# TensorE's loop over the six middle feed-forward chunks written out as straight code

### What does this kernel compute?

```python
x = x + rmsnorm(m @ w_out, g_mix_post)
h = rmsnorm(x, g_ffn_pre)
z = jnp.square(jax.nn.relu(h @ w_ff1))
return x + rmsnorm(z @ w_ff2, g_ffn_post)
```

### Which lines change?

TensorE's `Fori` becomes a Python `for`, so the six chunks stand one after the other in its code, and every count that it waits for is a constant. The loops of the other four engines stay as they were.

```diff
@@ -1156,7 +1156,7 @@
                     product(cb, more, idx, 1)
 
             chunk(0, 0, 0)
-            with pe.Fori(0, 2) as i:
+            for i in range(2):
                 for j in range(3):
                     chunk(1 + j, i, i * 3 + (1 + j))
             chunk(NCHUNK - 1, 0, NCHUNK - 1)
```

### Where does the old version spend its time?

How to read it: one execution, slowest core, us unless ns; L and a number is a source line. 1 busy time by engine, 2 the same in 40 slices (tenths; PEclk the granted TensorE clock), 3 DMA queues, 4 the chain that set the end, 5 groups by cost and what they waited for, 6 DMA issues and landing times.

```text
span 1929.7 us, 27718 instructions
## 1 busy us (share of the span) xinstructions
PE 1899.3 (98%) x10426; PEld 1750.7 (91%) x10426; DVE 1087.6 (56%) x1455; ACT 769.1 (40%) x1048; POOL 255.3 (13%) x306
## 2 busy tenths in 40 slices
PE   8999999999999999999999999999999999999997
PEld 8999999989999998887989889899798898998985
DVE  5664444443333424447684765856847758568556
ACT  4444434343322323335543443534434435344333
POOL 1463233220010102000010000100100001001001
PEclk8999999999999999999999999999999999999999
DMA  7458888855443436434494573673945836738531
GB/s 208 120 137 191 189 195 149 191 137 137 124 130 125 128 129 220 158 127 142 144 229 162 141 216 115 153 214 87 239 143 129 225 121 144 216 89 227 188 142 66
DMA packets 222988, 305.18 MB, mean 158 GB/s; under 512 B 16337, under 2 KB 139441, under 8 KB 221200
## 3 DMA queue, kind: packets, MB, share of 16 engines
q1 hardware_dynamic: 195056, 235.98, 42.0%
q0 software_dynamic: 27808, 67.55, 15.4%
HBM read 278.52 MB, written 10.23 MB: 150 GB/s over the span
## 4 chain that ended last, share of the span: by engine, by line
PE 95%; DVE 3%; issue 0%; ACT 0%; DMA 0%; DVEq 0%; SPq 0%; ACTq 0%
PE ps L617 19%; PE ps L619 19%; PE ps L618 19%; PE ps L1090 7%; PE ps L1091 7%; PE ps L1092 7%; PE ps L644 4%; PE ps L643 4%; PE ps L645 4%; DVE w_lo L2232 1%; PE ps L797 1%; PE ps L863 0%; PE ps L814 0%; DVE acc_a L2299 0%; PE ps L785 0%
## 5 line engine op out<-in xcount | busy, mean ns | idle before, releaser
L617 PE MATMUL ps<-ht_hi,w_hi 128*128 128x384 f32 x2000 | 675.8, 338 | 6.9 <-DVE ht_lo L1728 3.4
L619 PE MATMUL ps<-ht_hi,w_lo 128*128 128x384 f32 x2000 | 670.0, 335 | 0.0
L618 PE MATMUL ps<-ht_lo,w_hi 128*128 128x384 f32 x2000 | 669.7, 335 | 0.0
L1683 DVE TENSOR_TENSOR w_lo<-w_raw,w_hi 128x1024 fp32r<-128x1024 f32 x181 | 232.9, 1291 | 342.0 <-ACT w_hi L1175 341.8
L617 PEld LDWEIGHTS ps<-ht_hi,w_hi 128*128 128x128 f32 x2000 | 376.6, 188 | 9.4 <-issue 5.3
L618 PEld LDWEIGHTS ps<-ht_lo,w_hi 128*128 128x128 f32 x2000 | 376.5, 188 | 0.5
L619 PEld LDWEIGHTS ps<-ht_hi,w_lo 128*128 128x128 f32 x2000 | 376.4, 188 | 0.0
L1175 ACT CAST w_hi<-w_raw 128x1024 fp32r<-128x1024 f32 x181 | 189.8, 1053 | 281.9 <-PE ps L619 221.0
L2232 DVE TENSOR_TENSOR w_lo<-w_raw,w_hi 128x1024 fp32r<-128x1024 f32 x170 | 207.0, 1222 | 150.9 <-ACT w_hi L1590 150.6
L1590 ACT CAST w_hi<-w_raw 128x1024 fp32r<-128x1024 f32 x170 | 178.9, 1053 | 248.0 <-PE ps L619 136.0
L2232 DVE TENSOR_TENSOR w_lo<-x_raw,w_hi 128x1024 fp32r<-128x1024 f32 x159 | 193.7, 1221 | 113.9 <-ACT w_hi L1590 109.0
(11 more groups left out here) (321 smaller groups left out, 1933.6 us busy)
## 6 DMA issues: line engine op xcount, KB each, us to landing
w_raw<-in_w_ff_dram SPq DMA_DIRECT2D x136, 512.0 KB, 5.7
w_raw<-in_w_in_dram SPq DMA_DIRECT2D x130, 512.0 KB, 7.8
x_raw<-in_w_ff_dram SPq DMA_DIRECT2D x120, 512.0 KB, 6.0
w_raw<-in_w_out_dram SPq DMA_DIRECT2D x32, 512.0 KB, 4.0
kc<-in_cache_k_dram POOLq DMA_DIRECT2D x8, 1024.0 KB, 12.5
vc<-in_cache_v_dram POOLq DMA_DIRECT2D x8, 1024.0 KB, 13.3
w_raw<-in_w_attn_up_dram SPq DMA_DIRECT2D x16, 512.0 KB, 3.5
w_raw<-in_w_ff_dram POOLq DMA_DIRECT2D x14, 512.0 KB, 6.7
```

Of the source, the lines that this page charges most:

```text
L617: pe.matmul(out, wh[:, k, cols], x_hi[:, kk, :], start=(kk == 0), stop=False)
L618: pe.matmul(out, wh[:, k, cols], x_lo[:, kk, :], start=False, stop=False)
L619: last = pe.matmul(out, wl[:, k, cols], x_hi[:, kk, :], start=False, stop=(kk == k_last))
L1683: nc.vector.tensor_tensor(w_lo[:, u % RING, :], w_raw[:, u % RAWS, :], f32(w_hi[:, u % RING, :]), ALU.subtract).then_inc(lo_ready, 1)
```

### What were the times without the change?

| what | value |
|---|---|
| median of three runs | 1931.35 us (1930.48 to 1931.4) |
| the profiled execution's own time | 1931.3 us |
| its span in the profile | 1929.7 us |
| TensorE matmuls busy | 1899.3 us, 98% of the span, 10426 instructions |
| VectorE, ScalarE, GpSimd busy | 1087.6 us (56%), 769.1 us (40%), 255.3 us (13%) |
| chain that ended last | TensorE 95%, VectorE 3% |
| granted TensorE clock, mean | 0.994 |

### What happened to the run time?

New time over old: 1.0069, so slower.

The changed kernel takes 1944.31 us (median of four runs, 1941.95 to 1946.65) against 1930.91 us before: a ratio of 1.0069, with a 95% interval of 1.0058 to 1.0081. It is slower by 13.4 us.

What follows compares the result with a forecast made beforehand. The prediction took TensorE to bound the kernel and subtracted the jump's 2.89 us idle and 1.81 us slower matmuls, rounded to 4.7 us: 1931.35 - 4.7 = 1926.6 us, with a range of 1925.5 to 1929.4 us.

Steps and rivals of the forecast that it cites:

- TensorE sets the end, so what interrupts it costs almost one for one.: Feed-forward stage: TensorE busy 98% of the span, last-ending chain 95% TensorE, so interruptions set the end almost one for one.
- Without the jump TensorE gains 4.7 us: 2.89 us of idle time and 1.81 us at a lower granted clock.: Middle chunk behind the jump back: 132.63 against 127.90 us; 2.89 us idle plus 1.81 us slower matmuls, 4.70 us together.
- Constants in place of registers give nothing more.: TensorE's wait counts in the middle chunks: no further gain, since the chunk in the loop already runs without gaps.
- The jumps of ScalarE and VectorE stay hidden, with 0.7 us to spare.: Chunk behind the jump: their 4.95 and 4.91 us idle stay hidden; third weight unit ready 1403.56 us, needed near 1404.27.
- The way to no gain that was feared: Third weight unit: VectorE about 1.7 us later, TensorE idles 1 us, loses 1.81 us again: 1929.4 us; within 0.2%: 0.21.
- The change acts on this one interruption, so 1931.35 - 4.7 = 1926.6 us.: Whole kernel: only the jump between middle chunks changes, its full 4.7 us gain arrives; faster by over 0.2%: 0.76.

Runs made afterwards that it cites:

- the hint: The argument `hint_back_edge=True` given to TensorE's loop in the kernel before, loop kept, no code written out: 1925.86 us, ratio 0.9973.

### Why was the prediction wrong?

The main cause: with a longer TensorE program the transfers of the kernel's first 450 us landed later, the loads of the weights `w_in` above all, and TensorE waited for them before it reached the changed code. With the loop kept and 3,810 never-executed instructions put behind TensorE's last matmul, the kernel took 1949.66 us against 1930.98 us; all that the engines run differently there is a register move and a branch behind TensorE's last matmul. In the changed kernel the loads of 512 KB issued between 100 and 150 us took a median of 26.0 us in place of 18.3 us, and TensorE came to the first middle chunk 18.1 us later: 15.0 us were lost by 204 us, behind such loads, and 3.1 us near 431 us, behind a late load of the attention bias.

- *TensorE sets the end, so what interrupts it costs almost one for one.* Right, and it cut both ways: late transfers stopped TensorE between 140 and 200 us and again near 431 us, and that delay came out at the end (18.1 - 4.6 = 13.5 us, with spans 13.3 us apart).
- *Without the jump TensorE gains 4.7 us: 2.89 us of idle time and 1.81 us at a lower granted clock.* Right: the six middle chunks went from 772.2 to 767.6 us, 4.6 us less. With the loop kept and only the hint given, the kernel took 1925.86 us, 5.1 us under its kernel before, and the chunk behind the jump 127.93 us in place of 132.63. The idle 2.89 us at the jump went with the hint; no run shows what TensorE does in them.
- *Constants in place of registers give nothing more.* Right: a middle chunk took 127.90 us before and 127.92 us after.
- *The jumps of ScalarE and VectorE stay hidden, with 0.7 us to spare.* Right: the third weight unit of the chunk behind the jump, the first that is not converted ahead, was ready near 1421.7 us and needed at 1422.44 us. The way to no gain that was feared, a wait at that unit, did not come about.
- *The change acts on this one interruption, so 1931.35 - 4.7 = 1926.6 us.* This is the step that failed. The sum had no term for the 3,814 instructions that the written-out loop adds to TensorE's program; the prediction left them at nothing without a reason. The term was +18.1 us, in a part of the kernel whose code is the same.

Writing the loop out gained the 4.6 us of the jump and lost 18.1 us ahead of the loop, almost four times as much.

What stays open is how the length acts. It is not the engine's running of the code, since unexecuted code does the same; not the total of all programs, since 3,810 instructions on SyncE left the time at 1930.3 us; and not in proportion, since 768 on TensorE already cost 13 us (1944.42 against 1931.39 us). Which transfers are late goes with the program: the two programs of almost the same length (the changed one, and the one with the loop and unexecuted code) have nearly the same slow stretches, and other lengths have others. With the written-out loop and the 3,810 unexecuted instructions together, TensorE came 21.8 us late and waited 20.5 us of it at once, behind the attention bias on GpSimd's queue and not behind a load of `w_in`. The author's guess, that the length decides where code and tensors come to lie in memory and that the loads of `w_in` depend on it, was not shown: SyncE's code might then be expected to count as well, which it did not; the trace shows no addresses, and no run moved a tensor by itself.

### What carries over to other kernels?

Before a loop is written out, price the jump from the trace (here 4.7 us) and look for a way to remove it that adds no code: the loop's hint gave the whole gain (1925.86 us) with one instruction more. When a change alters the length of a program, compare the parts that it does not touch first, by the time at which the changed part begins; and before a difference is put down to what the code does, run the old code at the new length with instructions that never execute. This kernel's TensorE idled 1.2 us between 100 and 200 us while the loads of `w_in` took 18.3 us (median), and 11.3 us when they took 26.0 us; it lost up to 1% by such a shift (1949.66 us against 1930.98 us), so a small change to one like it has to be measured whole.

### What did the runs show of the hardware that had not been expected?

Instructions that TensorE never executes changed the time of a kernel by 13 to 19 us (1944.42 us with 768 of them, 1949.66 us with 3,810, against 1931 us), while as many on SyncE changed nothing (1930.3 us). The same sixteen loads of 512 KB, in a part where TensorE doesn't wait for them, took a median of 4.1 us in one program and 4.8 us in another; thirteen earlier ones took 4.1 and 3.8 us. And the lower clock behind the jump is not certain: in the kernel before, the gap of 2.89 us was followed by a slow stretch (granted clock 0.99 over the chunk, 1.81 us lost); with 768 unexecuted instructions added, the gap stayed (3.0 us), but the chunk behind it ran without the slow stretch, 128.0 us from its first matmul to the next chunk's at a granted clock of 1.00.
